# Splitting a step's 13 modulation dots 5, 3, 5 instead of 5, 5, 3 in a hybrid diffusion backbone

**Trace summary.** One profiled execution on the slowest core, in us unless ns is written; L12 is line 12 of the kernel. 1 busy time (PEld: TensorE's weight loads), 2 busy tenths in 40 slices (PEclk: granted clock), 3 DMA queues, 4 the chain that ended last, 5 costly groups with the idle time before them and its releaser, 6 DMA issues.

```text
span 829.4 us, 9085 instructions; the slowest of 8 cores (809.6 to 829.4 us)
## 1 busy us (share of the span) xinstructions
PE 775.5 (94%) x3596; PEld 603.0 (73%) x3596; DVE 702.0 (85%) x822; ACT 403.4 (49%) x437; POOL 18.5 (2%) x25
## 2 busy tenths in 40 slices
PE   4888999999999989999999899998999989889997
PEld 1557888788878878878898577676766768648774
DVE  3878689799798978978999888888988888989985
ACT  3534222222122222122368677777777772468883
POOL 0000000000000000000160000000000000100000
PEclk9879999999999999999999999998999999989999
DMA  8999787989999779597725799999999963279992
GB/s 258 312 334 332 249 274 276 315 284 317 273 301 338 247 279 343 214 337 247 311 102 189 274 333 327 342 339 326 328 339 341 369 248 151 93 246 338 337 378 91
DMA packets 33804, 234.94 MB, mean 283 GB/s; under 512 B 3681, under 2 KB 3809, under 8 KB 6498
## 3 DMA queue, kind: packets, MB, share of 16 engines
q1 hardware_dynamic: 33616, 234.11, 83.0%
q10 hardware_dynamic: 146, 0.25, 0.1%
HBM read 234.09 MB, written 0.26 MB: 283 GB/s over the span
## 4 chain that ended last, share of the span: by engine, by line
PE 52%; DVE 25%; DMA 19%; ACT 2%; issue 1%; POOL 0%; SPq 0%; DVEq 0%; ACTq 0%
DMA ring_blocks<-mod_blocks 15%; DVE ring_blocks L1030 7%; PE bank L1809 6%; PE bank L1810 6%; PE bank L1813 6%; PE bank L1505 5%; PE bank L1506 5%; PE bank L1507 5%; DVE h L1154 4%; PE bank L1511 3%; PE bank L1513 3%; PE bank L1512 3%; DVE set_lo L1059 3%; DMA raw_unit<-units 3%; DVE w_lo L1020 2%; PE bank L1846 2%
## 5 line engine op out<-in xcount | busy, mean ns | idle before, releaser
L1059 DVE TENSOR_TENSOR set_lo<-raw_unit,set_hi 128x2048 fp32r<-128x2048 f32 x94 | 211.5, 2284 | 1.1 <-ACT set_hi L732 1.1
L732 ACT ACTIVATE set_hi<-raw_unit 128x2048 fp32r<-128x2048 f32 x94 | 178.6, 1913 | 32.2 <-PE bank L1813 15.0
L1030 DVE SCALAR_TENSOR_TENSOR ring_blocks<-ring_blocks,silu_b 128x1024 f32<-128x1024 f32 x132 | 155.4, 1220 | 21.5 <-DMA ring_blocks<-mod_blocks 21.5
L1505 PE MATMUL bank<-a_hi,w_hi 128*128 128x512 f32 x336 | 133.3, 397 | 6.0 <-DVE a_lo L1080 3.6
L1506 PE MATMUL bank<-a_hi,w_lo 128*128 128x512 f32 x336 | 132.9, 395 | 0.0
L1507 PE MATMUL bank<-a_lo,w_hi 128*128 128x512 f32 x336 | 132.6, 395 | 0.0
L695 ACT ACTIVATE tmp_a<-bank 128x512 f32<-128x512 f32 x22 | 13.2, 599 | 153.9 <-PE bank L1507 153.9
L1809 PE MATMUL bank<-set_hi,x_split 128*96 128x512 f32 x208 | 84.5, 406 | 0.1
L1810 PE MATMUL bank<-set_lo,x_split 128*96 128x512 f32 x208 | 83.0, 399 | 0.0
L1505 PE MATMUL bank<-p_hi,w_hi 128*128 128x512 f32 (+1 forms) x192 | 73.4, 382 | 7.6 <-DVE h L1154 7.6
L1505 PEld LDWEIGHTS bank<-a_hi,w_hi 128*128 128x128 f32 x336 | 64.3, 191 | 21.0 <-issue 3.5
(11 more groups left out here) (226 smaller groups left out, 1234.0 us busy)
## 6 DMA issues: line engine op xcount, KB each, us to landing
raw_unit<-units SPq DMA_DIRECT2D x96, 1024.0 KB, 13.0
ring_blocks<-mod_blocks SPq DMA_DIRECT2D x66, 1024.0 KB, 10.9
raw_pair<-ff_pairs SPq DMA_DIRECT2D x20, 1024.0 KB, 9.7
raw_down<-ff_down_rows SPq DMA_DIRECT2D x11, 1024.0 KB, 12.0
gate_rows<-units SPq DMA_DIRECT2D x10, 1024.0 KB, 11.6
conv_memory<-units SPq DMA_DIRECT2D x9, 1024.0 KB, 12.1
h<-x_chunks SPq DMA_DIRECT2D x4, 512.0 KB, 8.5
raw_pair<-mod_first SPq DMA_DIRECT2D x2, 1024.0 KB, 14.0
```

Source lines behind the costliest of these rows:

```text
L732: act.activation(set_of(v)[0][:], whole_of(v)[:], ACT.Copy).then_inc(s_unit_hi, 1)
L1030: dve.scalar_tensor_tensor(out=blk, in0=blk, scalar=1.0, in1=silu_b[:], op0=ALU.mult, op1=ALU.mult, accum_out=mod_dot[:, column:column + 1 ...
L1059: dve.tensor_tensor(lo[:], whole_of(v)[:], hi[:].bitcast(F32), ALU.subtract).then_inc(s_unit, 1)
L1505: pe.matmul(bank, wh, xh, start=start, stop=False, skip_group_check=True)
```

**Timings so far.**

- timed runs: 845.35, 847.41, 851.42 us
- span of the profiled execution, slowest core (core 3): 829.4 us
- spans of cores 0, 2, 5, 6: 810.4, 815.6, 809.6, 815.4 us
- spans of cores 1, 3, 4, 7: 823.7, 829.4, 825.6, 823.5 us
- busy on core 3: TensorE, VectorE, ScalarE: 94%, 85%, 49%
- start of the last update of h in the first feed-forward, core 3 / core 5: about 426 / 410 us

**Computes.**

```python
m = jnp.split((silu_c @ w_mod[i] + b_mod[i])[:, None, :], N_MOD, axis=-1)   # N_MOD = 9, both layers
h = h + 0.5 * m[2] * swiglu(modulate(rms_norm(h), m[0], m[1]), w_ff_in[i, 0], w_ff_out[i, 0])

def swiglu(h, w_in, w_out):
    g, u = jnp.split(h @ w_in, 2, axis=-1)
    return (jax.nn.silu(g) * u) @ w_out
```

**Change tried.** The dots of a step stand in three groups: after `down_lo`, after the next step's first `pair_lo`, and among the eight updates of h. In a middle step the groups have 5, 3 and 5 dots instead of 5, 5 and 3. The five dots of the last group follow chunks 2, 4, 5, 6 and 7, one each; before, one dot followed chunk 2 and two followed chunk 5. The number of dots in a step and their order stay as they were, and so do the loads.

```diff
-    STEP_DOTS = [(2, 0, 2)] + [(5, 5, 3)] * (NI - 3) + [(5, 5, 2)]
+    STEP_DOTS = [(2, 0, 2)] + [(5, 3, 5)] * (NI - 3) + [(5, 3, 4)]
+    FLUSH_DOTS = (2, 4, 5, 6, 7)
...
                 for d in range(KD):
                     flush(i - 1, d)
-                    if d in (2, 5):
-                        ring_dots((STEP_DOTS[i - 1][2] + (d == 5)) // 2)
+                    if d in FLUSH_DOTS[:STEP_DOTS[i - 1][2]]:
+                        ring_dots(1)
                 if i < NI - 1:
                     pair_lo(i + 1, 1)
```

**Effect.** The kernel now needs 1.8% more time.

The changed kernel took 866.89 us, the median of six runs, against 851.36 us for the kernel before in the same comparison: a ratio of 1.018 with an interval of 1.012 to 1.024, where 835.5 us had been forecast. In this comparison every run of the changed kernel had cores at a lower granted clock, the profiled one on all eight, so TensorE's granted clock (1.00 is its upper level, 2.4 GHz) has to be read ahead of every other row. In the later comparisons only some runs had such cores: there the ratios and mean clocks leave out the runs that such cores made clearly longer, and the times are medians of all runs unless said otherwise.

A forecast was written before the change was run, and what follows sets the result against it. In the first feed-forward TensorE was to bound steps at about 32.65 us once VectorE's block waits shrank; some 12 us off the slowest core's 829.4 us took the time from 847.4 to 835.5 us, range 828 to 846 us.

The forecast's parts named there:

- The kernel's time falls with the slowest core's span, 829.4 to 817 us, and 847.4 to 835.5 us.: Whole kernel: the slowest core falls from 829.4 to about 817 us, and the time from 847.4 to 835.5 us.
- VectorE and TensorE run nearly level, and the slower cores lose their time to late blocks.: First feed-forward: 144 matmuls and 13 dots a step nearly level; VectorE waits 21.5 us for blocks on core 3.
- A slower core's waits shrink to those of the fastest, and 12 us are gained.: First feed-forward: core 3's block waits shrink to about core 5's 3.6 us, saving VectorE up to 18 us, the end 12.
- The pair freed by a step's first two dots is wanted some 4 us later, in the last group.: First feed-forward: that pair is wanted after the second product and three updates, 4 us later, beyond most waits, 1.5 us on average.
- Some 1.6 us are left to gain in each of seven or eight steps, 12 us.: First feed-forward: steps can't go under about 32.65 us, set by TensorE, leaving 1.6 us in each of seven or eight.
- The strongest way to the other side: dots among the updates hold TensorE, 856 us.: Updates: late blocks keep TensorE from its banks 1 us in each of nine steps, 856 us; slower by over 1%, 0.06.

**Why the prediction was wrong, and what of it held.**

**The main cause of the measured 866.9 us is TensorE's granted clock, not the new order.** In the profiled execution of the changed kernel it was 0.81 on all eight cores from 80 us to about 205 us, on two of them to 220 us, where all eight cores of the kernel before had been profiled at 1.00. At 0.81 TensorE started 78 matmuls in 20 us, at 1.00, the upper level of 2.4 GHz, 90. Three steps bound by TensorE took 37.8, 37.8 and 37.2 us instead of 32.6, together 15 us; two cores met further such stretches and ended at 866 to 868 us, the others at 828 to 837. The low clock was there at 80 to 100 us, ahead of the first dot that the change moves. And in two of the six timed runs four cores kept a mean clock of 0.974 to 0.984 and ended after 811 to 821 us, while the other four, at 0.895 to 0.915, ended after 850 to 862 us in the same execution. Measured again at an equal mean clock of 0.978, the same two kernels stood at 827.75 against 832.37 us on one chip (ratio 0.9944, 0.9928 to 0.9959) and at 826.67 against 831.23 us on another (0.9951, 0.9933 to 0.997). So the change gains half a per cent where the clock is the same.

The Trainium skill, "TensorE: Matmul & The Clock Gate", Part 1: The HAM clock gate, names a limit on peak current that takes a whole die to 13/16 of 2.4 GHz. The trace agrees in the level, 0.81 (13/16 is 0.8125); but in one execution two cores of a die stood at 0.81 and another core of that die at 1.00 through the same 40 us, so here it did not take the whole die.

Point by point:

- *The kernel's time falls with the slowest core's span, 829.4 to 817 us, and 847.4 to 835.5 us.* This is the step that failed for the sign: the forecast had no term for the clock. It took the clock of one profiled execution for that of the timed runs, and carried a gap of 18 us between span and time along as a constant. Wherever both are on record for one run the gap was 1.7 to 3.4 us, in the changed kernel's own six runs some 2 us; with that, a span of 829.4 us means a time of 831 us, which is what the kernel before took on two chips later. By that measure the timed runs that the forecast started from were slower executions than the profiled one.
- *VectorE and TensorE run nearly level, and the slower cores lose their time to late blocks.* This held. At an equal clock, on core 5 (the slowest before, 1.1 us from the slowest after), the waits for blocks were 22.9 us before and 17.8 us after, and TensorE's waits for the updates of h 9.6 and 4.4 us.
- *A slower core's waits shrink to those of the fastest, and 12 us are gained.* This step failed in size: 4.6 us were gained. The forecast counted up to 18 of the profiled core's 21.5 us of block waits as within the change's reach. But the change takes only the ninth and tenth of a step's 13 dots from ahead of the second product, and there 5.1 us were waited in all; 7.4 us stood ahead of the first step that changes, and 8.9 us at the eighth dot, in every second step. The chain of waits hid the eighth dot, as it follows only the wait that ended last: in the step from 195.98 to 230.62 us the eighth dot waited 1.92 us until 225.11 us, and the tenth another 0.59 us until 228.08 us. On core 5 at an equal clock the waits at the ninth and tenth dots went from 6.8 us to nothing, and those at the eighth stayed, 9.2 us before and 10.2 us after.
- *The pair freed by a step's first two dots is wanted some 4 us later, in the last group.* This holds only in every second step. With 13 dots a step and loads of two blocks, a pair straddles every other step boundary; it is freed by the first dot alone, and wanted 12.3 us later by the eighth, the last dot of the changed middle group, while the transfer took 15.3 us. With 14 and 12 dots in turn no pair straddles, those waits vanished, and the kernel took 823.4 us (ratio 0.9909, 0.9888 to 0.9931). The last update in the first feed-forward started at 427 us on the slowest profiled core of the kernel before, at 422 us in the changed one, and with the alternating split at 416 us on the slowest core that had the full clock.
- *Some 1.6 us are left to gain in each of seven or eight steps, 12 us.* No row gives this amount per step. The profiled core's nine middle steps lay 12.6 us in all above 32.65 us, so the total was near, but by luck: from the second of them on they alternated, 34.6 to 36.3 us and 32.65 to 33.0 us, as the eighth dot waits only in every second one, and that wait the change leaves.
- *The strongest way to the other side: dots among the updates hold TensorE, 856 us.* It did not come: TensorE waited less for the updates, not more. That the time nevertheless ended on that side had another cause.

What stays open: what lowered the clock in the first comparison, and whether the changed kernel meets such stretches more often than the kernel before. In that comparison the changed kernel stood some 40 us above its later time and the kernel before some 20 us above its own, so a share of the change in it is neither shown nor excluded. The clocks of the kernel before are not on record there (845 to 857 us in most of its runs); in the later rounds each of its runs between 842 and 849 us had cores at 0.936 to 0.954. On those two chips, nine of 45 runs of the kernel before and two of 12 of the changed one had cores under 0.96, which gives no sign that the change brings the low clock, but the runs are few. Setting one operand of nearly every matmul to zero left the times (832.72 us before, 828.16 us after) and the mean clock of 0.978 as they were, and four of those 20 runs still had cores under 0.96, so the low clock came even so.

**What to carry to other kernels.**

Before a difference of a per cent or two between two profiles is put down to the code, compare the granted clock stretch by stretch, above all ahead of the first instruction that differs; a timed run that lies far above the profiled span (18 us here, against some 2 us within one run) says that the two executions differed, and the clock is the first thing to look at. Where work is loaded in pairs and a step takes an odd number, follow a pair through two steps, not one. Before a wait is counted as a change's gain, look at which instruction it stands, and whether the change moves that one. In a ring of buffers, the distance in time from a slot's release to its next use has to exceed the transfer's landing time at every position of the step.

**What the runs showed of the hardware.**

- The clock of 0.81 ended without a pause of TensorE: it was busy all through 180 to 240 us, at 0.81 up to 200 us and at 1.00 from 220 us on.
- It also came with one operand of nearly every matmul zero: 0.81 from 770 to 800 us on one core of the kernel before with zeros, TensorE busy throughout.
- It can differ between cores of a die that run one program: 154 matmuls in 40 us on one core at 0.81, 178 on another at 1.00.
- Where cores ran at 0.81, the loads had more room: from 120 to 160 us of one execution the DMA engines were busy 77% of the time on a core at 0.81 and 87% on one at 1.00.
- Neighbouring cores got their loads unevenly. In two profiled executions of the kernel before, one core of each pair (0 and 1, 2 and 3, 4 and 5, 6 and 7) waited 13.2 to 22.9 us for blocks and the other 2.4 to 7.2 us; of cores 4 and 5 it was core 4 in one and core 5 in the other.
